# Expert weights on two DMA queues: gate and up issued by ScalarE, down by SyncE

### Which function is being tuned?

```python
def step(acc, inp):
    tok, wb, e = inp
    xb = xf[tok]
    hb = jax.nn.silu(jnp.dot(xb, we_gate[e])) * jnp.dot(xb, we_up[e])
    yb = jnp.dot(hb, we_down[e]).astype(jnp.float32)
    return acc.at[tok].add(wb[:, None] * yb), None
```

### What does the change do?

SyncE's `refill`, which issued gate and up of one expert and down of the expert before it, becomes `refill_down`. Gate and up are issued by ScalarE after the silu of expert e, for expert e+3, on ScalarE's own queue. The first three experts are still loaded by SyncE. The conditions under which a slot may be refilled are the same.

```diff
-            def refill(ex):
-                sp.wait_ge(gu_done, ex.n + (T - 2))
-                expert_gate_up(ex)
-                if ex.i is not None or ex.c > NSLOT:
-                    before = Expert(ex.c - 1, ex.i)
-                    sp.wait_ge(down_done, ex.n + (T - 3))
-                    expert_down(before)
-
-            refill(Expert(3))
+            def refill_down(ex):
+                sp.wait_ge(down_done, ex.n + (T - 2))
+                expert_down(ex)
+
+            refill_down(Expert(3))
             with sp.Fori(0, LOOPS) as i:
                 for j in range(3):
-                    refill(Expert(LOOP0 + j, i))
+                    refill_down(Expert(LOOP0 + j, i))
...
+            def refill_gate_up(ex):
+
+                act_e.wait_ge(gu_done, ex.n + (T - 2))
+                w = slot(L_EXPERT + ex.c)
+                for i, name in enumerate(("we_gate", "we_up")):
+                    act_e.dma_start(w[:, i * K * FF:(i + 1) * K * FF],
+                                    pick(a[name][0], ex.n).rearrange("(p k) f -> p (k f)", k=K)
+                                    ).then_inc(gu_loaded[expert_slot(ex)], 16)
...
             with act_e.Fori(0, LOOPS) as i:
                 for j in range(3):
                     ex = Expert(LOOP0 + j, i)
                     silu_packed(ex.n + T)
+                    refill_gate_up(ex.next(3))
                     scale_rows(ex.next(-1))
```

More of the change, by code:

```diff
@@ L529, in build, with pick @@
         block = ctx.enter_context(nc.Block())
+        def pick(w, n):
+            if isinstance(n, int):
+                return w[n]
+            return w[bass.ds(n, 1)].rearrange("o r c -> (o r) c")
         def further_blocks(eng, body):
@@ L610, in expert_down @@
                 load_down(L_EXPERT + ex.c, pick(a["we_down"][0], ex.n))
[L612 to L615, removed]
             for t in range(T - 1):
@@ L640, in _ @@
             store_stream(3)
-            def refill(ex):
-                sp.wait_ge(gu_done, ex.n + (T - 2))
-                expert_gate_up(ex)
-                if ex.i is not None or ex.c > NSLOT:
-                    before = Expert(ex.c - 1, ex.i)
-                    sp.wait_ge(down_done, ex.n + (T - 3))
-                    expert_down(before)
-            refill(Expert(3))
+            def refill_down(ex):
+                sp.wait_ge(down_done, ex.n + (T - 2))
+                expert_down(ex)
+            refill_down(Expert(3))
             with sp.Fori(0, LOOPS) as i:
                 for j in range(3):
-                    refill(Expert(LOOP0 + j, i))
+                    refill_down(Expert(LOOP0 + j, i))
             for c in range(LAST0, E):
-                refill(Expert(c))
-            sp.wait_ge(down_done, E - 1 + (T - 2))
-            expert_down(Expert(E - 1))
+                refill_down(Expert(c))
             def further(j, e):
@@ L840, in _ @@
             silu_packed(T)
+            refill_gate_up(Expert(3))
             for c in range(1, LOOP0):
                 silu_packed(T + c)
+                refill_gate_up(Expert(c + 3))
                 scale_rows(Expert(c - 1))
@@ L850, in _ @@
                 silu_packed(T + c)
+                if c + 3 < E:
+                    refill_gate_up(Expert(c + 3))
                 scale_rows(Expert(c - 1))
```

### Where does the old version spend its time?

The page is one execution under the profiler, slowest core; times in us unless marked ns, Lnnn a source line. Parts: engine busy times, 40 slices in busy tenths (PEclk is TensorE's granted clock), DMA queues, the critical chain, the costliest instruction groups (busy, mean ns, idle before and its releaser), DMA issues.

```text
span 1206.9 us, 31902 instructions
## 1 busy us (share of the span) xinstructions
PE 1086.6 (90%) x12852; PEld 898.8 (74%) x12853; DVE 499.3 (41%) x1268; ACT 369.6 (31%) x720; POOL 319.2 (26%) x375
## 2 busy tenths in 40 slices
PE   5899897898999999989999999999998989989982
PEld 4677674566888787468888888888887877878871
DVE  6877777885333333543322232322222222222210
ACT  5333335775323231102222232222222222222221
POOL 4533431100232320022223233222223222222211
PEclk9999998999999999989999999999999999999996
DMA  4322120001314126269999999999999999999983
GB/s 165 126 102 71 70 88 1 1 2 55 107 65 148 45 92 249 117 240 320 356 360 366 364 361 361 356 358 355 356 357 361 359 360 355 352 357 364 363 288 98
DMA packets 56305, 279.71 MB, mean 232 GB/s; under 512 B 6555, under 2 KB 6683, under 8 KB 31259
## 3 DMA queue, kind: packets, MB, share of 16 engines
q1 hardware_dynamic: 44922, 243.17, 53.2%
q0 software_dynamic: 11328, 35.79, 12.5%
HBM read 257.57 MB, written 25.69 MB: 235 GB/s over the span
## 4 chain that ended last, share of the span: by engine, by line
DMA 41%; PE 39%; DVE 12%; issue 3%; ACT 2%; POOLq 1%; SPq 1%; POOL 0%; ACTq 0%
DMA ring<-in_we_up 25%; DMA sum_rows<-pairs,work 14%; PE banks L1533 6%; PE banks L1799 6%; PE banks L1535 6%; PE banks L1534 6%; DVE w_low L453 3%; PE banks L1794 2%; PE banks L1593 2%; PE banks L1699 2%; PE banks L1610 2%; DMA v<-xn_rows,work 1%; DVE prob L990 1%; DVE work L932 1%; PE banks L1504 1%
## 5 line engine op out<-in xcount | busy, mean ns | idle before, releaser
L1794 PE MATMUL banks<-ring,xT 128*32 128x384 f32 x3072 | 347.9, 493 | 28.7 <-DMA ring<-in_we_up 28.7
L1799 PE MATMUL banks<-xT,ring 128*32 128x96 f32 x4096 | 354.7, 248 | 0.0
L1799 PEld LDWEIGHTS banks<-xT,ring 128*32 128x32 f32 x4096 | 340.9, 111 | 0.0
L1452 POOL DMA_INDIRECT sum_rows<-pairs,work x64 | 99.0, 1546 | 278.4 <-issue 278.4
L1533 PE MATMUL banks<-w_high,x_high 128*128 128x512 f32 x384 | 155.8, 406 | 10.1 <-DVE w_low L453 7.6
L1534 PE MATMUL banks<-w_low,x_high 128*128 128x512 f32 x384 | 151.9, 396 | 0.0
L1535 PE MATMUL banks<-w_high,x_low 128*128 128x512 f32 x384 | 151.8, 395 | 0.0
L1246 DVE TENSOR_TENSOR hiddenT<-xT,banks 32x192 f32<-32x192 f32 x64 | 23.0, 360 | 300.0 <-ACT xT L811 300.0
L1794 PEld LDWEIGHTS banks<-ring,xT 128*32 128x32 f32 x3072 | 119.3, 109 | 32.4 <-DMA ring<-in_we_up 31.7
L1824 PE MATMUL banks<-ring,hiddenT 128*32 128x512 f32 x768 | 133.7, 597 | 2.1 <-ACT pairs L823 2.1
L1827 PE MATMUL banks<-ring,hiddenT 128*32 128x256 f32 x512 | 132.6, 382 | 0.0
(11 more groups left out here) (181 smaller groups left out, 1560.0 us busy)
## 6 DMA issues: line engine op xcount, KB each, us to landing
ring<-in_we_gate SPq DMA_DIRECT2D x64, 1024.0 KB, 20.5
ring<-in_we_up SPq DMA_DIRECT2D x64, 1024.0 KB, 24.4
ring<-in_we_down SPq DMA_DIRECT2D x64, 1024.0 KB, 26.1
ring<-in_w_in SPq DMA_DIRECT2D x10, 2048.0 KB, 9.3
ring<-in_w_out SPq DMA_DIRECT2D x2, 2048.0 KB, 8.6
xs<-in_x SPq DMA_DIRECT2D x4, 512.0 KB, 6.3
ring<-in_w_branch_b SPq DMA_DIRECT2D x2, 1024.0 KB, 5.0
xn_rows<-prob SPq DMA_DIRECT2D x4, 512.0 KB, 4.4
```

The costliest lines, as they stand in the source:

```text
L1452: move_rows(ex, lambda rows: nc.gpsimd.indirect_dma_start(out=sum_rows[:, :], out_offset=bass.IndirectOffsetOnAxis(ap=dst_b[0:rows, ex.buf ...
L1794: mm(strip(main, q), x[:, q * STRIP:(q + 1) * STRIP], w[:, :, k, 0:F_MAIN], start=(k == 0), stop=(k == K - 1))
L1799: ins = mm(side[:, part * CAP:(part + 1) * CAP], w[:, s, k, F_MAIN + c:FF:2], x, start=(k == 0 and part == 0), stop=(k == K - 1), skip_gro ...
```

### How long did it take before?

| | before |
|---|---|
| median of 3 runs | 1209.35 us (1208.18 to 1214.93) |
| profiled execution, its own time | 1208.67 us |
| its span in the profile | 1206.9 us |
| PE busy | 1086.6 us (90%) |
| DVE, ACT, POOL busy | 499.3 (41%), 369.6 (31%), 319.2 (26%) us |
| granted TensorE clock, mean | 0.98 |
| DMA from 700 to 1160 us | mean 358 GB/s |
| moved in all | 279.71 MB |

### What was expected?

The prediction took full DMA engines to bound the kernel while the experts run. It added 1.5 us for the tail and 9 us for later scatters to 1209.35, giving 1220 us, with a range of 1203 to 1243.

### Did it help?

Change in run time: +3.2%.

The changed kernel takes 1248.77 us (median of 4 runs, 1247.14 to 1253.08) beside 1210.76 us of the kernel before: a ratio of 1.0322, 95% interval 1.0296 to 1.0348. It is slower by 38 us in the medians, 39 us by the ratio. The profiled execution's span is 1247.8 us, 40.9 more than before, at a mean granted clock of 0.967.

The account below looks back on a forecast made before the run.

Parts of the forecast that it names:

- the full engines set the pace: While the experts run, direct queue 78.9% and software queue 23.1% fill the sixteen DMA engines; up weights hold 25% of the span.
- a scatter would take 1.2 us more: On GpSimd's scatters: with equal turns per queue, 2.4 us against one competitor, 3.6 against two, so 1.2 us more each.
- 18 scatters carry it: Scatters hold 14% of the chain, 169 us or some 18 scatters; at 1.2 us more each, 21 us.
- a slower pace empties the engines and gives most of it back: While the experts run, a slower pace empties the engines again, so 9 us is taken for the scatters, not 21.
- gate and up land later and only the tail is shifted, by 1.5 us: At the last expert: down lands early, gate and up are the last bytes; 1 MB takes 2.9 us, 1.5 counted.
- the issue on ScalarE costs nothing: Gate and up are issued after a silu of 0.33 us, within the 2.4 us ACT otherwise waits, at no cost.
- The way to the other side: Over 600 us of experts, two direct queues move 365, not 358 GB/s: 12 us, about 1198 us; over 0.5% faster: 0.2.

### Why was the prediction wrong?

**It named the right chain, and gave it a quarter of its weight.** The prediction was 1220 us with a range up to 1243; 1248.77 us was measured. The main cause of the loss is the serial chain of scatters: with down on a queue of its own each lands later (9.15 us after its issue in the mean, instead of 8.40), the next one waits for it, and the gathers behind them pace all the experts. Shown: with all weights on one queue the loss is nil (1208.39 beside 1208.46 us), though ScalarE issues them; with gate and up on SyncE's queue and down on ScalarE's it is 36 us (1244.69 beside 1208.46 us). When the scatters go to three sets of rows, so that none waits for the one before it (the output then lacks two thirds of the experts' sum), two queues take 1221.13 and one takes 1207.89 us, 13 us apart; with the chain they are 39 us apart. So about 26 of some 39 us need the chain, and about 13 do not.

**That the full engines set the pace: half right.** The trace before showed the queues taking 102% of the engines and the up weights at 25% of the chain. But the scatters stood at 14% beside them, and those 14% were one unbroken stretch: 20 scatters from 560 to 760 us held the pace, and the weights took over from 780 us. Taking the scatters' chain away from the kernel before changed nothing in the sum (ratio 0.9996). Even beside the weights the scatters had hardly any slack: in the mean a scatter landed after 8.40 us and the next was issued 1.8 us later, 10.2 us in all, and an expert took 10.2 us.

**That a scatter would take 1.2 us more: right in direction, too large.** It was worked out from equal turns among the queues that have work. Over all scatters from 600 to 1150 us the mean landing rose by 0.75 us (8.40 to 9.15). The packets themselves do not take longer: from 640 to 1100 us those of 4 KB on the software queue (scatters and gathers) took 268 ns in the mean before and 262 ns after, so what grew is the time between them. The Trainium skill, "DMA: Bandwidth & Descriptors", section "Queues, rings and completion order", says that an engine takes turns between the queues that have work for it, a packet at a time. The landing times go that way, but the order of packets on one engine was not read here, and equal turns alone do not give the sizes. In the kernel with two queues and no chain, where both direct queues had packets under way for 66% of a scatter's time, scatters landed in 8.58 us instead of 8.24; in the changed kernel, where that was 48%, the rise was twice as large. So that the second direct queue makes the scatters land later is shown; how it does so stays open.

**That 18 scatters carry it: this step failed.** The prediction multiplied 1.2 us by the 18 scatters that 14% of the span stand for, 21 us. That share tells how often the chain was the last wait before the change, not how often it will be after it. After, 58 scatters at 9.2 us, 43% of the span, are in the chain. From 600 to 1150 us the pace rose by 0.67 us for every expert, from 10.19 to 10.86, and from the first scatter's issue to the last one's, 63 steps, the kernel lost 34.8 us. The term to add was the new pace less the old one, times all the experts.

**That a slower pace empties the engines and gives most of it back (21 us cut to 9): this failed too.** The engines did empty a little, from 1.02 to between 0.95 and 1.01 in the windows of 100 us, and up landed after 11.3 us instead of 25.0. But gate, up and down are still refilled at every expert, both direct queues had packets under way for about half of a scatter's time, and the scatters stayed at 8.9 us in the median.

**That gate and up land later and only the tail is shifted, by 1.5 us: not in this kernel.** Gate and up land sooner, and the time from the last scatter's issue to the end is the same, 16.2 and 16.1 us. Without the chain it is nearer: up lands in 24.5 us and down in 10.6 us, and from the silu of expert 58 on two queues take 3.7 us longer than one. But that kernel is still 13 us slower than its one-queue twin. About 5 us go with the rate, 353 instead of 358 GB/s at the same full share, and another 5 us appear in the first 16 experts. The prediction had neither.

**That the issue on ScalarE costs nothing: right.** The kernel with all three transfers issued there is not slower. **The way to the other side, 365 GB/s by two queues: no.** The rate fell, from 358 to 353 GB/s. The Trainium skill states in "DMA: Bandwidth & Descriptors", section "Issuing engines are not separate DMA queues", that transfers issued by several engines run on the same 16 DMA engines. This case agrees in that the rate does not rise with the second queue.

**What is open.** Of the 40.9 us between the profiled spans 6.2 lie ahead of the first scatter: the first expert's silu starts at 540.3 instead of 533.9 us, and the first packet on ScalarE's queue moves only behind it, at 541.3 us. So the second queue was not yet in use when they were lost. With the sides changed this silu starts at 535.7 us, without the chain at 538.5 us with two queues and at 535.3 with one; one profiled execution of each does not tell what of this belongs to the change. The granted clock of the changed kernel is lower (0.967 against 0.980, and 0.95 from 700 to 800 us and from 900 to 1000 us). From 560 to 1160 us it drops to the lower level 8 times, the kernel before 2 times. But the one-queue kernel on ScalarE drops 6 times with no loss, and the two-queue kernel without the chain, where TensorE hardly waits for rows (3.6 us), 10 times: the number of drops does not go with the loss or with those waits. PE was busy for 1099.1 us instead of 1086.6. What the clock adds to the loss was not separated.

### What carries over to other kernels?

A second direct queue did not add bandwidth where the engines were full, and it made the transfers of another queue land later; that is paid for where somebody waits for such a transfer at each step. Before splitting a queue, look for a serial chain on another one, and compare its pace (landing plus gap to the next issue) with the period of the loop. Where the two are nearly equal, the price is the new pace less the old period, times all iterations, not the chain's old share of the critical path. That share may come from one part of the loop alone, while the chain is close behind in the rest.

### What did the runs show of the hardware?

- With the scatters' chain taken away and a full share of 1.02 in both, one direct queue beside the software queue moved 358 GB/s and two moved 353 (700 to 1100 us, one profiled execution each).
- With a second direct queue at work the scatters of GpSimd landed later: 9.15 instead of 8.40 us where each waits for the one before, 8.58 instead of 8.24 us where none does (means, 600 to 1150 us).
- Landing times show who is short of what: the same up transfer landed after 25.0 us when the engines set the pace, and after 11.3 us when the scatters did, at an engine share still between 0.95 and 1.01. A share near 1 was no proof that the engines were the limit.
- A drop of the granted clock in the changed kernel came with a wait of TensorE: from 590 to 600 us, where PE was busy for 6.91 of 10 us, the mean granted clock was 0.72; in the kernel before, busy for 9.61 us, it was 1.00.
